# Modulation vectors from scaled weight pieces summed on VectorE, ScalarE and GpSimd, in place of TensorE products

## Chip, cores and metric

One core of one Trainium2 chip. The metric is the device time of one execution in microseconds, the median of several runs.

## The reference

Two layers of a diffusion backbone share a stream of 512 latent and 256 context tokens of width 1024. What matters here is the modulation: two conditioning vectors (latent and context) go through a matrix of 1024 x 6144 per layer, and the six parts of the result are shift, scale and gate of the mixer and of the FFN.

```python
m_lat = jnp.split((s_c @ mod_w[layer] + mod_b[layer])[:, None, :], 6, axis=-1)
m_ctx = jnp.split(s_cc @ mod_w[layer] + mod_b[layer], 6, axis=-1)
```

s_c and s_cc are the SiLU of the two conditioning vectors. Parts 0, 1, 2 are shift, scale and gate of the mixer, 3, 4, 5 those of the FFN. Layer 0 is the even layer: gated spatial MLP beside grouped-query attention, then a convolutional FFN. Layer 1 is the odd one: Conformer convolution beside latent attention, then an FFN of the latent tokens alone. In layer 1 the context needs only parts 0 and 1.

## The kernel before

One program, in float32. A weight slot is a tile of 128 x 2048. SP loads it to w_raw (`w_load`), ScalarE rounds it to w_hi (`round_hi`, L265), VectorE takes the rest to w_lo (`take_lo`, L271), and TensorE multiplies high with high, high with low and low with high, each slot in its turn. All rings have two buffers.

The stages in order: modulation of the first part and a norm ("pre0"); ten slots that project to the even mixer ("evz", L1237, L1454); attention; output projection; 22 slots of FFN ("ff0", `ffn_pe`, `ffn_act`, `ffn_dve`); its output; then the odd layer.

The modulation runs beside these. A piece is 128 rows x 2048 columns of mod_w, 1 MB. `m_products` (L349) multiplies it by the two conditioning columns, padded to 32, in four matmuls of 512 columns, one for each group of 32 output partitions of PSUM bank 6. Eight pieces make a block of 2048 outputs. The block is then copied to SBUF as rows (`m_rows`), turned to columns by four matmuls against sel (`m_turn`, L371) and added to the bias as modc (`m_columns`). There are six blocks. Block 0 comes first, with eight buffers. Blocks 1 and 2 (16 pieces) lie in slots 0 to 7 of the even stage, two in each, with turns in slots 5 and 9. Blocks 3 to 5 (24 pieces) lie in FFN slots 2 to 13, two in each, with a turn at the end of slots 5, 9 and 13. These 12 slots are a loop of three rounds, the others a loop or single.

The order on each engine around the change:

- TensorE in an even slot waits for w_lo, and from slot 2 for the copy of its PSUM banks two slots earlier. In an FFN slot it waits for w_lo and for `evac` of two slots earlier.
- VectorE in an even slot s: the mean of the squares of slot s - 1, if that was a q or k slot (0, 2, 3, 4, 5); take_lo of slot s + 1; the scaling by rstd (L1473); the copy of slot s out of PSUM (L1485). In an FFN slot: take_lo, taps copied, four taps of the convolution (L745), two products (L754).
- ScalarE in an FFN slot u: round_hi of slot u + 1, then when TensorE is done with slot u two activations (L710, L712), then SiLU (L716).
- GpSimd in the even stage: rstd by a power (L402) and, when L1473 is done, the rotary part in 12 instructions (L1021 to L1029). In the FFN it has nothing to do.
- SP: loads in program order; a load that has to wait for its buffer holds up those behind it.

Of the kernel before, what the change touches and what calls it, by code (L numbers as in the profile page):

```python
# [51 lines left out]
MODB = 3  # L52


def build(nc, x, ctx, cvec, wpack, modw, modb, normg, ffcw, rope_ev, rope_od, qkg, aln, wsT, bs,
          odcw, odcln, gcq, gckv, out):
    es = ExitStack()
    with es:
# [18 lines left out]
        m_raw = [at("m_raw0", R_MOD, [P, SLOT]), at("m_raw1", R_A + 57 * KIB, [P, SLOT])]  # L77
# [125 lines left out]
        m_landed = [sem(f"m_landed{i}") for i in range(2)]  # L203
        m_used = sem("m_used")
# [127 lines left out]
        M_ONE = 2 * KD  # L332

        def m_buffer(q):

            return 0 if q < KD + M_ONE else q % 2

        def m_loaded(q):

            return (q - KD if q < KD + M_ONE else (q - KD - M_ONE) // 2 + (0 if q % 2 else M_ONE)) + 1  # L340

        def m_load(sp, q, back):

            r = m_buffer(q)
            if q > KD:
                sp.wait_ge(m_used, q + 1 - back)
            sp.dma_start(m_raw[r][:, :], modw[q]).then_inc(m_landed[r], 16)
# [8 lines left out]
        def m_slots(pe, q, n, i=None):  # L356

            more = 0 if i is None else i
            if q % KD == 0:
                pe.wait_ge(m_row_ready, more + q // KD)  # L360
            for p in range(q, q + n):
                pe.wait_ge(m_landed[m_buffer(p)], more * 64 + 16 * m_loaded(p))
            for p in range(q, q + n):
                m_products(m_raw[m_buffer(p)], p % KD)

        def m_turn(pe, g, i=None):

            more = 0 if i is None else i
            pe.wait_ge(m_row_ready, more + (g + 1))
            for j in range(4):  # L370
                last = nc.tensor.matmul(PS[:, SELBANK, 384 + 8 * j:392 + 8 * j], m_row[:, j * P:(j + 1) * P],  # L371
                                        sel[:, :, :].rearrange("p g s -> p (g s)"), start=True, stop=True)
            last.then_inc(m_sel_ready, 1)

        def m_rows(dve, g, i=None):

            more = 0 if i is None else i
            dve.wait_ge(m_used, more * KD + KD * (g + 1))
            nc.vector.tensor_copy(m_row[:, :], PS[:, MODBANK, :]).then_inc(m_row_ready, 1)

        def m_columns(dve, g, i=None):

            more = 0 if i is None else i
            dve.wait_ge(m_sel_ready, more + (g + 1))
            layer, c0 = g // MODB, 16 * (g % MODB)
            cs = slice(c0, c0 + 16) if i is None else bass.ds(i * 16 + c0, 16)
            nc.vector.tensor_tensor(
                modc[:, layer, cs, :].rearrange("p (g j) s -> p g j s", j=4),
                PS[:, SELBANK, 384:416].rearrange("p (j g s) -> p g j s", g=4, s=2),
                modb_sb[:, layer, cs].rearrange("p (g j) -> p g j", j=4).unsqueeze(3).to_broadcast([P, 4, 4, 2]),  # L390
                ALU.add).then_inc(m_evac, 1)
# [101 lines left out]
        def out_pe(pe, st, n0, kt, tiles, before=None):  # L493
# [3 lines left out]
            for q, (s, j, h, k) in enumerate(out_ktiles(kt)):  # L497
# [16 lines left out]
                for qq, jj, kk, t in steps:  # L514
# [5 lines left out]
                    if q == 0 and before is not None and OUTB[t] == 7:  # L520
                        pe.wait_ge(m_evac, 2 * MODB)
# [147 lines left out]
        def ffn_pe(pe, st, n0, tok, q0, norm):  # L669


            def slot(ns, i=None, step=2):
                n = n0 + ns
                weights(pe, n, i, step)
                if ns >= 2:
                    pe.wait_ge(S(st, "evac"), (0 if i is None else i * step) + (ns - 1))

                def between(at):
                    if ns == 0:
                        pre_step(pe, norm, at, tok // P)  # L680
                    if q0 is not None and step == 4 and at == 3:
# [3 lines left out]
                feature_slot(ns, n, tok, between).then_inc(w_used, 1)  # L685
            slot(0)
            slot(1)
            rest = 2
            if q0 is not None:
                with pe.Fori(0, MODB) as i:  # L690
                    for ns in range(2, 6):
                        slot(ns, i, 4)
                rest += 4 * MODB
            with pe.Fori(0, (JF - rest) // 2) as i:
                slot(rest, i)
                slot(rest + 1, i)

        def ffn_act(act, st, layer, n0, tok, after):

            def slot(u, i, last=False):  # L700
# [3 lines left out]
                round_hi(act, n0 + u + 1, i=i)  # L704
                ii = 0 if i is None else i
# [10 lines left out]
                nc.scalar.activation(y[:, 0:tok], y[:, 0:tok], ACT.Silu).then_inc(S(st, "silu"), 1)  # L716
            slot(0, None)
# [8 lines left out]
        def ffn_dve(dve, st, layer, n0, tok, A, q0, after):  # L726
            def slot(u, i, last_slot=False, step=2):
# [3 lines left out]
                if q0 is not None and step == 4 and u == 5:  # L731
                    m_rows(dve, q0 // KD, i)
# [3 lines left out]
                if q0 is not None and step == 4 and u == 5:  # L736
                    m_columns(dve, q0 // KD, i)
# [19 lines left out]
            slot(0, None)  # L757
            slot(1, None)
            rest = 2
            if q0 is not None:  # L760
                with dve.Fori(0, MODB) as i:
                    for u in range(2, 6):
                        slot(u, i, step=4)
                rest += 4 * MODB
            with dve.Fori(0, (JF - 2 - rest) // 2) as i:
                slot(rest, i)
                slot(rest + 1, i)
            slot(JF - 2, None)
# [189 lines left out]
        def _(sp):  # L958
# [7 lines left out]
            m_load(sp, KD, 1)  # L966
            for k in range(N_EVZ):
                w_load(sp, EV0 + 2 + k)
                for q in range(KD + 2 * k + 1, min(KD + 2 * k + 3, KD + M_ONE)):
                    m_load(sp, q, 1)  # L970
            for n in range(EVO0 + 2, F10 + 3):
                w_load(sp, n)
            q = KD + M_ONE
            sp.wait_ge(S("eva", "qtr"), len(units(False)))
            m_load(sp, q, 1)
            m_load(sp, q + 1, 2)
            w_load(sp, F10 + 3)
            for u in range(2, 2 + 4 * MODB):
                w_load(sp, F10 + u + 2)
                if u + 1 < 2 + 4 * MODB:  # L980
                    m_load(sp, q + 2 * (u - 1), 2)
                    m_load(sp, q + 2 * (u - 1) + 1, 2)
            n = F10 + 4 + 4 * MODB
# [18 lines left out]
        def _(pool):  # L1002
# [37 lines left out]
            prenorm_pool(pool, "pre1", NT)  # L1040
            out_pool(pool, "ffo0", NT)
# [22 lines left out]
        def _(act):  # L1064
# [71 lines left out]
            ffn_act(act, "ff0", 0, F10, TOK, lambda: parts_0_1("ffo0", "ff0", JF, NT, A_ff))  # L1136
# [81 lines left out]
            ffn_act(act, "ff1", 1, F11, LAT, lambda: parts_0_1("ffo1", "ff1", JF, LT, A_ff_lat))  # L1218
# [6 lines left out]
        def _(pe):  # L1225
# [11 lines left out]
            for s in range(N_EVZ):  # L1237
# [579 lines left out]
```

## Time and profile before

| | |
|---|---|
| median of 3 runs | 2028.26 us (2028.02 to 2035.86) |
| the profiled execution: time | 2032.5 us |
| its span, first to last instruction | 2030.7 us |
| TensorE busy, matmul | 1839.5 us (91%) |
| VectorE busy | 977.6 us (48%) |
| ScalarE busy | 661.2 us (33%) |
| GpSimd busy | 161.0 us (8%) |
| mean granted TensorE clock | 0.962 of 2.4 GHz |

Busy time is the union of an engine's instructions. PE is TensorE, DVE VectorE, ACT ScalarE, POOL GpSimd, SP the queue that issues the loads. A row of a timeline gives start and length in us, engine, line, operation, output and inputs with their shapes, and in brackets the idle time ahead of it and who ended it.

### The profile page before, as it was taken

The page shows a single profiled execution, that of the slowest core. Times are in us where ns is not written, and L with a number is a line of the kernel's source. Part 1 is how long each engine was busy: PE and PEld are TensorE (multiplying, and loading weights), DVE is VectorE, ACT ScalarE, POOL GpSimd, SP SyncE. Part 2 cuts the span into 40 slices and gives each one's busy share as a digit, 9 for nine tenths or more (in the row PEclk, how much of TensorE's full clock was granted, in tenths as well). Part 3 has the DMA queues.
Part 4 walks back from the last instruction along what each step waited for, and adds up shares of the span by engine and source line. Part 5 has one row for each costly group of instructions (what it writes and reads, how often), then busy time and mean ns, then how long its engine had stood idle before and what let it go on. Part 6 is the DMA issues. An engine that isn't in the chain of part 4 may idle for free.

```text
span 2030.7 us, 25329 instructions
## 1 busy us (share of the span) xinstructions
PE 1839.5 (91%) x10166; PEld 1530.7 (75%) x10166; DVE 977.6 (48%) x1561; ACT 661.2 (33%) x1036; POOL 161.0 (8%) x179
## 2 busy tenths in 40 slices
PE   4899989999599999999999689779888979999997
PEld 2899879777488778887777579668776758888776
DVE  3333457744632322334443548768675454444454
ACT  3223146523421221222233422234344442332343
POOL 2235010000400000000000210101000020000000
PEclk8999989999799999999999799899999989999999
DMA  7444200011134433111121122010002212222221
GB/s 294 164 149 172 84 1 1 1 47 64 56 113 178 178 134 142 62 62 62 51 74 63 45 77 90 21 42 1 1 1 70 97 42 103 86 100 103 83 104 62
DMA packets 25227, 166.66 MB, mean 82 GB/s; under 512 B 3505, under 2 KB 4017, under 8 KB 5809
## 3 DMA queue, kind: packets, MB, share of 16 engines
q1 hardware_dynamic: 23264, 163.60, 22.0%
q10 hardware_dynamic: 1872, 1.82, 0.3%
q8 instruction: 62, 1.02, 0.2%
q14 instruction: 29, 0.23, 0.0%
HBM read 163.31 MB, written 2.10 MB: 81 GB/s over the span
## 4 chain that ended last, share of the span: by engine, by line
PE 78%; DVE 8%; issue 4%; DVEq 3%; ACT 3%; POOL 1%; DMA 1%; ACTq 0%; POOLq 0%; SPq 0%
PE PS L282 11%; PE PS L286 11%; PE PS L284 11%; PE PS L527 7%; PE PS L529 7%; PE PS L528 7%; PE PS L315 3%; PE PS L316 3%; PE PS L317 3%; PE PS L843 3%; PE PS L352 2%; DVEq L893 2%; PE PS L831 1%; DMA mod_raw<-modw 1%; DVE cat_od L1536 1%
## 5 line engine op out<-in xcount | busy, mean ns | idle before, releaser
L282 PE MATMUL PS<-HTh,w_hi 128*128 128x512 f32 (+1 forms) x1184 | 364.3, 360 | 5.5 <-DVE HTl L436 3.5
L286 PE MATMUL PS<-HTh,w_lo 128*128 128x512 f32 (+1 forms) x1184 | 362.9, 359 | 0.0
L284 PE MATMUL PS<-HTl,w_hi 128*128 128x512 f32 (+1 forms) x1184 | 361.5, 358 | 0.0
L271 DVE TENSOR_TENSOR w_lo<-w_raw,w_hi 128x2048 fp32r<-128x2048 f32 x103 | 236.7, 2299 | 122.7 <-ACT w_hi L265 115.1
L527 PE MATMUL PS<-w_hi,a_hi 128*128 128x512 f32 x680 | 275.4, 405 | 20.2 <-DVE a_lo L545 10.5
L528 PE MATMUL PS<-w_lo,a_hi 128*128 128x512 f32 x680 | 266.8, 392 | 0.0
L529 PE MATMUL PS<-w_hi,a_lo 128*128 128x512 f32 x680 | 266.7, 392 | 0.0
L282 PEld LDWEIGHTS PS<-HTh,w_hi 128*128 128x128 f32 x1184 | 196.9, 189 | 51.4 <-issue 10.1
L745 DVE SCALAR_TENSOR_TENSOR yb<-PS,cws,yb 128x511 f32<-128x511 f32 (+1 forms) x132 | 83.2, 658 | 294.8 <-ACTq L714 290.8
L286 PEld LDWEIGHTS PS<-HTh,w_lo 128*128 128x128 f32 x1184 | 196.9, 189 | 33.9
L284 PEld LDWEIGHTS PS<-HTl,w_hi 128*128 128x128 f32 x1184 | 195.7, 189 | 33.1
L265 ACT ACTIVATE w_hi<-w_raw 128x2048 fp32r<-128x2048 f32 x103 | 196.1, 1904 | 74.6 <-PE PS L317 38.5
L527 PEld LDWEIGHTS PS<-w_hi,a_hi 128*128 128x128 f32 x680 | 128.8, 189 | 63.3 <-issue 34.0
L315 PE MATMUL PS<-w_hi,HTh 128*128 128x256 f32 (+1 forms) x544 | 155.8, 286 | 7.3 <-POOLq L248 7.3
L710 ACT ACTIVATE yb<-PS,cws 128x512 f32<-128x512 f32 x44 | 34.3, 779 | 375.4 <-PE PS L286 375.4
L316 PE MATMUL PS<-w_lo,HTh 128*128 128x256 f32 (+1 forms) x544 | 153.9, 283 | 0.0
L317 PE MATMUL PS<-w_hi,HTl 128*128 128x256 f32 (+1 forms) x544 | 153.8, 283 | 0.0
L528 PEld LDWEIGHTS PS<-w_lo,a_hi 128*128 128x128 f32 x680 | 129.0, 190 | 29.0 <-issue 3.2
L529 PEld LDWEIGHTS PS<-w_hi,a_lo 128*128 128x128 f32 x680 | 128.7, 189 | 27.5
L654 POOL TENSOR_TENSOR rstd<-rstd,halfneg 128x1 f32<-128x1 f32 x20 | 22.7, 1135 | 1303.8 <-DVE rstd L616 1303.8
L315 PEld LDWEIGHTS PS<-w_hi,HTh 128*128 128x128 f32 x544 | 105.1, 193 | 20.9 <-issue 13.4
L316 PEld LDWEIGHTS PS<-w_lo,HTh 128*128 128x128 f32 x544 | 105.3, 193 | 0.0
(247 smaller groups left out, 2446.4 us busy)
## 6 DMA issues: line engine op xcount, KB each, us to landing
w_raw<-wpack SPq DMA_DIRECT2D x103, 1024.0 KB, 4.8
m_raw<-modw SPq DMA_DIRECT2D x40, 1024.0 KB, 4.9
mod_raw<-modw SPq DMA_DIRECT2D x8, 1024.0 KB, 19.4
X<-x SPq DMA_DIRECT2D x1, 2048.0 KB, 8.6
out<-X SPq DMA_DIRECT2D x4, 512.0 KB, 2.8
X<-ctx SPq DMA_DIRECT2D x1, 1024.0 KB, 10.8
alnb<-aln ACTq DMA_DIRECT2D x1, 512.0 KB, 3.6
csn<-rope_ev ACTq DMA_DIRECT2D x1, 256.0 KB, 3.8
```

Of the source, the lines that this page charges most:

```text
L265: nc.scalar.activation(w_hi[r][:, :], w_raw[r][:, :], ACT.Copy).then_inc(wh_ready, 1)
L271: nc.vector.tensor_tensor(w_lo[r][:, :], w_raw[r][:, :], w_hi[r][:, :].bitcast(F32), ALU.subtract).then_inc(wl_ready, 1)
L282: nc.tensor.matmul(o, wh, xh, start=start, stop=False)
L284: nc.tensor.matmul(o, wh, xl, start=False, stop=False)
L286: last = nc.tensor.matmul(o, wl, xh, start=False, stop=stop)
L315: nc.tensor.matmul(o, xh, w_hi[r][:, wc], start=k == 0, stop=False)
L316: nc.tensor.matmul(o, xh, w_lo[r][:, wc], start=False, stop=False)
L317: last = nc.tensor.matmul(o, xl, w_hi[r][:, wc], start=False, stop=k == KD - 1)
L527: nc.tensor.matmul(o, ah, w_hi[n % 2][:, wc], start=kk == 0, stop=False)
L528: nc.tensor.matmul(o, ah, w_lo[n % 2][:, wc], start=False, stop=False)
L529: last = nc.tensor.matmul(o, al, w_hi[n % 2][:, wc], start=False, stop=kk == kt - 1)
L745: last = nc.vector.scalar_tensor_tensor(out=y[:, a + dst:a + dst + n], in0=g[:, src:src + n], scalar=cws[u2][:, w:w + 1], in1=y[:, a + dst ...
```

## The change

Block 0 stays as it is. The other ten parts of 1024 outputs ("chunks") are computed from pieces of 128 x 1024, 0.5 MB: each is multiplied, partition by partition, by its conditioning value (sT) and added up over its eight pieces in m_acc, one accumulator for each stream; then one set of four matmuls with ones sums over the partitions (`m_sum`), and rows, turn and columns follow as before for 1024 outputs of both streams. Chunks 0 to 2 are done by VectorE in even slots 0 to 7 (`m_unit`), with sums in slots 3, 6 and 8. Chunks 3 to 9 are done in FFN slots 2 to 18: ScalarE makes the products (`m_scale`), GpSimd adds them (`m_add`), with sums in slots 5, 8, 11, 13, 15, 17 and 19. Chunks 3 to 5 have both streams, the context's product goes through one tile m_tmp. Chunks 6 to 9 have the latent's alone. There are three buffers for pieces. The FFN slots of layer 0 are written out instead of looped. The cut of the diff leaves out the buffers, the layout in memory and the loops:

```diff
+CHUNKS = [(0, 2), (0, 3), (0, 4), (0, 5)] + [(1, m) for m in range(6)]
+EV_CHUNKS = 3
+EV_UNITS = {0: (0, 3), 1: (3, 6), 2: (6, 8), 3: (8, 11), 4: (11, 14), 5: (14, 16), 6: (16, 19), 7: (19, 24)}
+EV_SUM = {3: 0, 6: 1, 8: 2}
+FF_UNITS = {2 + 3 * c + i: (24 + 8 * c + 3 * i, 24 + 8 * c + min(3 * i + 3, 8)) for c in range(3) for i in range(3)}
+FF_UNITS.update({11 + i: (48 + 4 * i, 52 + 4 * i) for i in range(8)})
+FF_SUM = {5: 3, 8: 4, 11: 5, 13: 6, 15: 7, 17: 8, 19: 9}
...
+        def m_load(sp, u):
+
+            if u >= 3:
+                sp.wait_ge(m_done, u - 2)
+            sp.dma_start(m_raw[m_buffer(u)][:, :], modu[u]).then_inc(m_landed[u % 3], 16)
...
+        def m_unit(eng, ops, u):
+
+            c, k = divmod(u, KD)
+            raw, acc = m_raw[m_buffer(u)], m_acc[0 if c < EV_CHUNKS else 1]
+            eng.wait_ge(m_landed[u % 3], 16 * (u // 3 + 1))
+            if k == 0 and c:
+                eng.wait_ge(m_summed, c)
+            for g in range(2 if CHUNKS[c][0] == 0 or CHUNKS[c][1] < 2 else 1):
+                if k == 0:
+                    ops.tensor_scalar(acc[g][:, :], raw[:, :], sT[:, k, g:g + 1], None, ALU.mult)
+                else:
+                    ops.scalar_tensor_tensor(out=acc[g][:, :], in0=raw[:, :], scalar=sT[:, k, g:g + 1], in1=acc[g][:, :],
+                                             op0=ALU.mult, op1=ALU.add)
+            eng.drain().then_inc(m_done, 1)
...
+        def m_scale(act, u):
+
+            c, k = divmod(u, KD)
+            raw, acc = m_raw[m_buffer(u)], m_acc[1]
+            act.wait_ge(m_landed[u % 3], 16 * (u // 3 + 1))
+            if k == 0:
+                act.wait_ge(m_summed, c)
+            if both(c):
+                act.wait_ge(m_done, u)
+                nc.scalar.activation((m_tmp if k else acc[1])[:, :], raw[:, :], ACT.Copy, scale=sT[:, k, 1:2])
+                act.drain()
+            nc.scalar.activation((raw if k else acc[0])[:, :], raw[:, :], ACT.Copy, scale=sT[:, k, 0:1])\
+                .then_inc(m_scaled, 1)
+
+        def m_add(pool, u):
+
+            c, k = divmod(u, KD)
+            raw, acc = m_raw[m_buffer(u)], m_acc[1]
+            pool.wait_ge(m_scaled, u - EV_CHUNKS * KD + 1)
+            if k:
+                nc.gpsimd.tensor_tensor(acc[0][:, :], acc[0][:, :], raw[:, :], ALU.add)
+                if both(c):
+                    nc.gpsimd.tensor_tensor(acc[1][:, :], acc[1][:, :], m_tmp[:, :], ALU.add)
+            pool.drain().then_inc(m_done, 1)
+
+        def m_sum(pe, c):
+
+            pe.wait_ge(m_done, KD * (c + 1))
+            pe.wait_ge(m_row_ready, c + 1)
+            for g in range(4):
+                last = nc.tensor.matmul(PS[32 * g:32 * g + 32, MODBANK, :], ones[:, 0:32],
+                                        m_acc[0 if c < EV_CHUNKS else 1][g // 2][:, g % 2 * 512:g % 2 * 512 + 512],
+                                        start=True, stop=True, tile_position=(0, 32 * g))
+            last.then_inc(m_summed, 1)
...
-                    if q0 is not None and step == 4 and at == 3:
-                        m_slots(pe, q0 + 2 * (ns - 2), 2, i)
-                    if q0 is not None and step == 4 and ns == 5 and at == 14:
-                        m_turn(pe, q0 // KD, i)
+                    if mods and ns in FF_SUM and at == 2:
+                        m_sum(pe, FF_SUM[ns])
+                    if mods and ns in FF_SUM and at == 13:
+                        m_turn(pe, FF_SUM[ns] + 1)
...
                 round_hi(act, n0 + u + 1, i=i)
+                if mods:
+                    for unit in range(*FF_UNITS.get(u, (0, 0))):
+                        m_scale(act, unit)
...
                 def between(step):
-                    if 2 * s < M_ONE and step in (8, 32):
-                        m_slots(pe, KD + 2 * s + step // 32, 1)
-                    if s in (5, 9) and step == 2:
-                        m_turn(pe, s // 4)
+                    if s in EV_SUM and step == 2:
+                        m_sum(pe, EV_SUM[s])
+                    if s in EV_SUM and step == (14 if s >= 8 else 32):
+                        m_turn(pe, EV_SUM[s] + 1)
...
                     last.then_inc(S("evz", "xn"), 1)
+                for u in range(*EV_UNITS.get(s, (0, 0))):
+                    m_unit(dve, nc.vector, u)
                 layer_norm(s, 3)
                 layer_norm(s, 4)
                 b = 3 * (s % 2)
```

## Rows read from the trace of the kernel before

**Rows 1.** Page, chain that ended last: share of the span by engine.
```profile
PE 78%; DVE 8%; issue 4%; DVEq 3%; ACT 3%; POOL 1%; DMA 1%; ACTq 0%; POOLq 0%; SPq 0%
```
**Rows 2.** Windows, even stage and first FFN: stretch, its length, busy time by engine, clock.
```profile
core 0: us, PE busy (x) PEld busy (x) DVE busy (x) ACT busy (x) POOL busy (x), PEclk, DMA share, GB/s
60.00:250.00 190.00, 190.00 (x1469) 170.12 (x1468) 67.50 (x128) 42.39 (x140) 55.54 (x66) 1.00 0.39 143
550.00:800.00 250.00, 248.20 (x1465) 198.62 (x1464) 78.70 (x113) 54.80 (x56) 3.19 (x2) 1.00 0.39 147
```
**Rows 3.** Timeline of TensorE in the even stage: start us, us, instruction.
```profile
60.46 0.28 PE L316 MATMUL PS<-w_lo,HTh 128*128 128x256 f32 x1
60.57 0.28 PE L317 MATMUL PS<-w_hi,HTl 128*128 128x256 f32 x1
60.78 1.07 PE L352 MATMUL PS<-m_raw,s 128*32 128x512 f32 x8
61.78 0.39 PE L315 MATMUL PS<-w_hi,HTh 128*128 128x256 f32 x1
```
**Rows 4.** Timeline of ScalarE in the FFN: the first activation of five slots.
```profile
698.18 0.78 ACT L710 ACTIVATE yb<-PS,cws 128x512 f32<-128x512 f32 x1 [12.68 <-PE PS L286]
717.19 0.78 ACT L710 ACTIVATE yb<-PS,cws 128x512 f32<-128x512 f32 x1 [12.68 <-PE PS L286]
737.10 0.78 ACT L710 ACTIVATE yb<-PS,cws 128x512 f32<-128x512 f32 x1 [13.58 <-PE PS L286]
...
814.03 0.78 ACT L710 ACTIVATE yb<-PS,cws 128x512 f32<-128x512 f32 x1 [13.58 <-PE PS L286]
830.99 0.78 ACT L710 ACTIVATE yb<-PS,cws 128x512 f32<-128x512 f32 x1 [10.63 <-PE PS L286]
```
**Rows 5.** Lines L447 and L585: count, ns min/median/max, first and last start, forms.
```profile
L447 POOL TENSOR_TENSOR HTl<-pre_tmp,HTh x16: 1267/1818/3772, 42.2 to 1651.0; 128x768 fp32r<-128x768 f32 x12, 128x512 fp32r<-128x512 f32 x4
...
L585 ACT ACTIVATE xn<-X,rstd x6: 1132/1140/1148, 525.1 to 1633.2; 128x1024 f32<-128x1024 f32 x6
```
**Rows 6.** Timeline of ScalarE, the rounding after a slot's activations.
```profile
721.62 1.90 ACT L265 ACTIVATE w_hi<-w_raw 128x2048 fp32r<-128x2048 f32 x1
```
**Rows 7.** Page, DMA issues: KB each, median us to landing.
```profile
m_raw<-modw SPq DMA_DIRECT2D x40, 1024.0 KB, 4.9
```
**Rows 8.** Lines L647 and L417, columns as in rows 5.
```profile
L647 DVE SCALAR_TENSOR_TENSOR X<-O,rstd,X x20: 1274/1278/1281, 516.2 to 2026.2; 128x1024 f32<-128x1024 f32 x20
...
L417 DVE TENSOR_SCALAR xn<-X,rstd x16: 744/744/754, 15.0 to 1634.6; 128x1024 f32<-128x1024 f32 x16
```
**Rows 9.** Timeline of VectorE in the even stage, between the copies of two slots.
```profile
136.57 1.89 DVE L1485 COPY Zq<-PS 128x512 f32<-128x512 f32 x3 [6.16 <-PE PS L317]
...
146.81 3.24 DVE L1473 SCALAR_TENSOR_TENSOR Zq<-Zq,rstd,qkgb 128x128 f32<-128x128 f32 x12
156.21 1.89 DVE L1485 COPY Zq<-PS 128x512 f32<-128x512 f32 x3 [6.16 <-PE PS L317]
```
**Rows 10.** Timeline of GpSimd, same slot: first and last of 12 instructions.
```profile
150.13 0.74 POOL L1021 TENSOR_TENSOR sA<-Zq,csn 128x256 f32<-128x256 f32 x1 [5.04 <-DVE Zq L1473]
...
158.41 0.76 POOL L1029 TENSOR_TENSOR Zq<-Zq,sB 128x256 f32<-128x256 f32 x1
```
**Rows 11.** Timelines of GpSimd and VectorE where they meet, and line L271.
```profile
51.87 3.77 POOL L447 TENSOR_TENSOR HTl<-pre_tmp,HTh 128x768 fp32r<-128x768 f32 x1 [1.40 <-ACT HTh L460]
...
99.18 0.76 POOL L1029 TENSOR_TENSOR Kt<-Kt,sB 128x256 f32<-128x256 f32 x1
...
99.30 2.78 DVE L271 TENSOR_TENSOR w_lo<-w_raw,w_hi 128x2048 fp32r<-128x2048 f32 x1
...
L271 DVE TENSOR_TENSOR w_lo<-w_raw,w_hi x103: 2280/2293/2778, 51.7 to 2006.1; 128x2048 fp32r<-128x2048 f32 x103
```
**Rows 12.** TensorE's first product of the even stage, and windows behind it.
```profile
55.89 0.55 PE L315 MATMUL PS<-w_hi,HTh 128*128 128x256 f32 x1 [7.26 <-POOLq L248]
...
57.00:60.00 3.00, 3.00 (x16) 3.00 (x16) 0.00 (x0) 1.91 (x1) 0.00 (x0) 0.50 1.00 384
60.00:63.00 3.00, 3.00 (x25) 2.03 (x24) 1.67 (x1) 0.00 (x0) 0.00 (x0) 0.98 0.43 104
```

More of the change, by code:

```diff
@@ new lines, in m_columns @@
+        def m_columns(dve, b):
+            dve.wait_ge(m_sel_ready, b + 1)
+            if b == 0:
+                nc.vector.tensor_tensor(
+                    modc[:, 0, 0:16, :].rearrange("p (g j) s -> p g j s", j=4),
+                    PS[:, SELBANK, 384:416].rearrange("p (j g s) -> p g j s", g=4, s=2),
+                    modb_sb[:, 0, 0:16].rearrange("p (g j) -> p g j", j=4).unsqueeze(3).to_broadcast([P, 4, 4, 2]),
+                    ALU.add).then_inc(m_evac, 1)
+            else:
+                layer, m = CHUNKS[b - 1]
+                for g in range(2):
+                    last = nc.vector.tensor_tensor(
+                        modc[:, layer, m * KD:(m + 1) * KD, g].rearrange("p (h j) -> p h j", j=4),
+                        PS[:, SELBANK, 384:400].rearrange("p (j s h) -> p s h j", s=2, h=2)[:, g],
+                        modb_sb[:, layer, m * KD:(m + 1) * KD].rearrange("p (h j) -> p h j", j=4), ALU.add)
+                last.then_inc(m_evac, 1)
@@ L716, in slot @@
                 nc.scalar.activation(y[:, 0:tok], y[:, 0:tok], ACT.Silu).then_inc(S(st, "silu"), 1)
+            if mods:
+                for u in range(JF):
+                    slot(u, None, u == JF - 1)
+                return
             slot(0, None)
@@ L730, in slot @@
                 take_lo(dve, n0 + u + 1, i, step)
-                if q0 is not None and step == 4 and u == 5:
-                    m_rows(dve, q0 // KD, i)
+                if mods and u in FF_SUM:
+                    m_rows(dve, FF_SUM[u] + 1)
                 nc.vector.tensor_copy(cws[u2][:, :],
@@ L735, in slot @@
                     .then_inc(S(st, "tap"), 1)
-                if q0 is not None and step == 4 and u == 5:
-                    m_columns(dve, q0 // KD, i)
+                if mods and u - 1 in FF_SUM:
+                    m_columns(dve, FF_SUM[u - 1] + 1)
+                if mods and u == max(FF_UNITS):
+                    dve.wait_ge(m_done, KD * len(CHUNKS))
                 if last_slot:
@@ L756, in slot @@
                 last.then_inc(S(st, "evac"), 1)
[L757 to L768, printed above, removed]
+            if mods:
+                for u in range(JF - 1):
+                    slot(u, None)
+            else:
+                slot(0, None)
+                slot(1, None)
+                with dve.Fori(0, (JF - 4) // 2) as i:
+                    slot(2, i)
+                    slot(3, i)
+                slot(JF - 2, None)
             slot(JF - 1, None, True)
@@ L1040, in _ @@
             prenorm_pool(pool, "pre1", NT)
+            for u in range(EV_CHUNKS * KD, KD * len(CHUNKS)):
+                m_add(pool, u)
             out_pool(pool, "ffo0", NT)
```

143 lines of the change are left out of this document (63 added, 80 removed).

## The prediction

> **What bounds the kernel now.** I read the chain of waits first: TensorE carries most of it [rows 1], so an edit is worth what it does to TensorE's order of work. The windows of the two stages that the change touches come next [rows 2]: TensorE is busy for 190.0 of 190 us in the even stage and 248.2 of 250 us in the first FFN, at full clock, with VectorE, ScalarE and GpSimd mostly idle. So a TensorE instruction removed there shortens the kernel by its whole length, as long as nobody else becomes late. The timelines give the lengths. In the even stage the last product before a piece starts at 60.57 and the next one after it at 61.78; without a piece that step is 0.12 (60.46 to 60.57), so one 2048-column piece (eight records of L352) costs 1.09 us [rows 3]. In the FFN the first activation of a slot marks the end of TensorE's slot: 19.01 us apart with two pieces (698.18 to 717.19), 19.91 with a turn as well, 16.96 without either [rows 4]: two pieces 2.05 us, a turn 0.90.
>
> **The change, part by part.** *Removed from TensorE:* 16 pieces and 2 turns in the even stage, 16 x 1.09 + 2 x 0.90 = 19.2 us; 24 pieces and 3 turns in the FFN, 12 x 2.05 + 3 x 0.90 = 27.3 us. *Added:* a sum over the partitions has the form of one piece (four 32-column matmuls of 512 columns), so 3 x (1.09 + 0.90) = 6.0 us and 7 x (1.03 + 0.90) = 13.5 us. If nothing waited, that would be 13.2 us less in the even stage, 13.8 in the FFN, 27.0 together. The first eight pieces stay as they are. Bytes are the same; each transfer is half as large. SP issues each half piece behind the end of the addition of three pieces earlier, and the next weight load behind those; they are asked for a slot ahead, so this is hidden. The unrolled FFN slots cost nothing: before, slots in the loop and out of it are both 16.96 apart.
>
> *The FFN: ScalarE and GpSimd as a chain.* For chunks 3 to 5 both streams are needed, and there is one m_tmp: m_scale waits (m_done) until GpSimd has added the piece before. ScalarE's product of 1024 columns takes 1.14 us, two with a drain 2.35. The GpSimd addition of 1024 columns isn't in the trace; 768 columns take 1.82 and 512 take 1.27 (median and minimum of L447), so 2.14 ns per column more gives 2.36, and two with a drain and hand-over 4.95 [rows 5]. Bounds: 1.82 (no slower than 768 columns) and 2.7 (if part of VectorE's conversion falls on it). A piece with additions therefore takes 7.3 us, the first of a chunk (no additions) 2.65. Behind the waiting ScalarE stand its slot's two activations, for which VectorE and then TensorE wait. From the first activation to the end of the next rounding ScalarE's slot takes 6.33 us (717.19 to 723.52) [rows 4, 6]. Take TensorE's end of slot 1 as zero. ScalarE: rounding ends 6.3; slot 2 (first piece and two with additions, 12.3) 18.6; slot 3 (2 x 7.3 + 2.35 = 16.95) 18.6 + 6.33 + 16.95 = 41.9; slot 4 (two pieces, 9.65) 41.9 + 6.33 + 9.65 = 57.9; GpSimd's last additions 62.8. TensorE enters slot 5 at 50.9 and reaches the sum two steps later, at 53.0, where it waits for all eight pieces: a stall of 9.8. Slot 5 then ends at 79.7 and the next two chunks repeat it from there: 79.7 + 6.33 + 12.3 = 98.3 is under slot 6's end plus 2; ScalarE's later slots end at 102.9 and 118.9, GpSimd's at 123.8, TensorE is at the sum at 115.7: 8.1. Twice. Stalls: 9.8 + 8.1 + 8.1 = 26.0. With 1.82 us per addition the same working gives 12, with 2.7 it gives 36. Chunks 6 to 9 need one stream: no m_tmp, four products of 1.14 per slot; only the fourth piece waits for a transfer (an addition, then under the 4.9 us that 1 MB takes [rows 7]), so ScalarE is through some 10 us after its rounding, 16 against a TensorE slot of 17. Cost 0, bounds 0 and 3.
>
> *The even stage: VectorE.* One scalar_tensor_tensor of 1024 columns from SBUF takes 1.28, two with a drain 2.54; a chunk's first piece uses tensor_scalar, 0.74 each, 1.48 [rows 8]. In a slot after a q or k slot VectorE already runs a round trip: from its copy (136.57) over ScalarE's squares, the mean and the weight's low part to the end of the scaling by rstd (146.81 + 3.24) it is 13.5 us, and the next copy waits for TensorE at 156.21 [rows 9]. The new pieces go between, ahead of the copy: 13.5 + 6.5 (slot 3), + 7.6 (slot 4), + 5.1 (slot 5), 59.7 us together. TensorE's three slots are 19.64 - 2.18 = 17.46 each, with sum and turn 2.0, so it reaches the sum in slot 6 at 54.8 and waits 4.9. On top comes the port. GpSimd's rotation, 12 instructions of 0.71 from 150.13 to 159.17 [rows 10], begins exactly where the new pieces begin. An addition of GpSimd that started under VectorE's w_lo took 3.77 against 1.82, and a w_lo that started under a rotation 2.78 against 2.29: whoever comes second waits for the whole other instruction [rows 5, 11]. If each of the 16 VectorE instructions of the eight pieces waits for one rotation instruction, 16 x 0.71 = 11.3 more: the stall lies between 4.9 and 16.2. I take 13, nearer the upper end, since both colliding rows show a full wait. For the third chunk VectorE's five pieces in slot 7 (12.7 us, behind a conversion) end 0.7 to 5 us after TensorE reaches slot 8's sum; I take 2.5.
>
> *The clock.* Idle time of 7.26 us was followed by about 4 us of work at 1.2 GHz (granted 0.50 in 57 to 60 us, 0.98 from 60 on) [rows 12], which loses 2.1 us. Four stalls of 8 us and over: 2.1 in the even stage, 6.3 in the FFN; bounds 0 and 14 in all.
>
> The sum: even stage -13.2 + 13 + 2.5 + 2.1 = +4.4; FFN -13.8 + 26.0 + 6.3 = +18.5; together +22.9 us. The profiled execution has a span of 2030.7 and a time of 2032.5, the median of the runs is 2028.3; 2028.3 + 22.9 = 2051.
>
> The rule in the Trainium skill that speaks against this change is in "GPSIMD Engine Reference", section 4.1 (Engine selection): elementwise work belongs on VectorE, since GpSimd is about two times slower with two inputs. The trace agrees and goes further: 1.82 us for 768 columns [rows 5] against VectorE's 2.29 for 2048 [rows 11]. By the page's 4497 ns for 2048 columns an addition of 1024 would be estimated at 2.3 us and the sum would be 1 us lower. "SBUF — State Buffer", section "Who interferes with whom", says that the port is an exclusive lock, taken by VectorE only with two SBUF inputs or in its two-port modes. By that the FFN's taps, which read PSUM and one SBUF tile, are free of it, and my sum has nothing for them; the collisions of [rows 11] agree with the lock.
>
> **The rivals.** *Faster: the waits stay hidden.* 27.0 us less, 2001. Its point is ScalarE's and GpSimd's chain per chunk: with additions of about 1.4 us or less the first sum is not late. The trace has 1.27 already for 512 columns, which speaks against it. *One stage only stalls.* FFN alone as worked out: -13.2 + 18.5 = +5, 2034. Even stage alone: +4.4 - 13.8 = -9, 2019. Both are within 0.5%. That VectorE's two-operand work really overlaps the rotation (lower ends: even stage -7.6, and 1.82 us additions with a lower clock loss: FFN 0) would give 2021. *Much slower: the port counts in the FFN too.* If the taps (four instructions, 2.4 us a slot) also wait for an addition of 2.36 in nine slots, up to 21 more, so 2072 with the central values and 2090 with the upper ones. For it: the last additions of each slot do run under the taps. Against: VectorE's copy from PSUM at 156.21 ran under the rotation and took 1.89, the same as the one at 136.57 [rows 9, 10].
>
> **How the numbers follow.** Forecast (both stages stall) 0.70; much slower 0.10; one stage or neither stalls in full, within 0.5%, 0.14; waits hidden, faster, 0.06. A measurement of this kernel tells about 0.5% (10 us) from no change. The forecast's own bounds are 2021 (lower ends) and 2070 (upper ends of additions, port and clock, +42); the range leaves out some 10 in 100 at each side, the lowest ends of both stages together among them: 2027 to 2072. Slower by over 0.5% is above 2038: 0.79; within: 0.14; faster: 0.07.
>
> **What would show it.** Right: L352 is left with 64 records; TensorE idle of 8 to 10 us ahead of the sum in FFN slots 5, 8 and 11, released by GpSimd, and of 5 to 16 us in even slot 6, released by VectorE; half clock after each; FFN slots without sums still 16.96. GpSimd additions of 2.2 to 2.5 us. Wrong: ScalarE waits for no addition, or GpSimd's 1024 columns take under 1.5 us, or TensorE stays at 190 of 190 us in the even stage.

## The result, and the profile after

The changed kernel takes 2049.82 us (median of 4 runs, 2048.52 to 2052.19) against 2030.55 for the kernel before on the same chip: 1.0093 times, with a 95% interval of 1.0067 to 1.0118. That is 19.3 us more, in an interval of 14 to 24. The prediction said 22.9 more and 2051. The profiled execution has a span of 2047.1 us and a time of 2048.84.

The two profiled executions, cut at the same instructions (from the start to the first product of the even stage; from there to the spatial-gating matmuls; from the first activation of FFN slot 1 to that of slot 21):

| us | start | even stage | between | FFN | rest | span |
|---|---|---|---|---|---|---|
| before | 55.9 | 196.4 | 331.0 | 367.9 | 1079.5 | 2030.7 |
| after | 56.5 | 195.6 | 331.7 | 385.6 | 1077.7 | 2047.1 |

So the whole loss is in the FFN (+17.7). The even stage comes out level (-0.8). The other three stretches, which both kernels run alike, differ by 0.5 in sum.

The page shows the same in its chain that ended last (shares of the span by engine; before in [rows 1]) and in its first line (busy us, share, instructions):

```profile
PE 1818.3 (89%) x9966; PEld 1530.4 (75%) x9966; DVE 1060.1 (52%) x1629; ACT 749.3 (37%) x1116; POOL 368.7 (18%) x249
...
PE 61%; DVE 10%; issue 9%; POOLq 5%; ACT 5%; DVEq 4%; POOL 4%; DMA 1%; ACTq 1%; SPq 0%
```

TensorE's share of the chain falls from 78% to 61%. GpSimd and its queue, 1% before, now have 9%.

Windows of the two stages, columns as in [rows 2]; the kernel before has 180.00 and 270.00 us of TensorE in these two stretches, at clock 1.00:

```profile
60.00:240.00 180.00, 169.10 (x1319) 161.93 (x1318) 125.18 (x167) 42.55 (x141) 92.53 (x66) 0.97 0.35 120
560.00:830.00 270.00, 243.83 (x1368) 206.42 (x1367) 81.64 (x117) 119.64 (x115) 124.37 (x52) 0.95 0.36 125
```

TensorE is idle for 10.9 us in the first and 26.2 us in the second. Its timeline has the places. Each row is the sum of a chunk (the first one a product of slot 6), with the idle time ahead of it in brackets. L371 and L399 are the drains at the end of a piece in `m_unit` (VectorE) and `m_add` (GpSimd):

```profile
166.12 0.39 PE L324 MATMUL PS<-w_hi,HTh 128*128 128x256 f32 x1 [1.71 <-DVE w_lo L280]
175.04 1.94 PE L406 MATMUL PS<-m_acc,ones 128*32 128x512 f32 x8 [7.94 <-DVEq L371]
216.76 1.07 PE L406 MATMUL PS<-m_acc,ones 128*32 128x512 f32 x8 [1.25 <-DVEq L371]
646.26 1.94 PE L406 MATMUL PS<-m_acc,ones 128*32 128x512 f32 x8 [9.55 <-POOLq L399]
709.37 1.94 PE L406 MATMUL PS<-m_acc,ones 128*32 128x512 f32 x8 [8.67 <-POOLq L399]
771.93 1.94 PE L406 MATMUL PS<-m_acc,ones 128*32 128x512 f32 x8 [7.95 <-POOLq L399]
```

The three FFN stalls were forecast at 9.8, 8.1 and 8.1 and are 9.55, 8.67 and 7.95. The one in even slot 6 is 9.65 (1.71 + 7.94) where 13 stood, that of slot 8 1.25 where 2.5 stood. Where the row says 1.94 for the sum instead of 1.07, TensorE is at half clock after the stall. The windows from 642 on show it (the clock is the third figure from the end). A mean of 0.58 over 648 to 652 is half clock for about 3.4 of the 4 us, so TensorE works for some 5.1 us at half clock after this stall:

```profile
642.00:648.00 6.00, 1.74 (x8) 0.20 (x8) 3.63 (x7) 3.19 (x4) 4.16 (x2) 0.50 0.09 23
648.00:652.00 4.00, 4.00 (x17) 3.33 (x14) 2.63 (x3) 3.45 (x3) 0.00 (x0) 0.58 0.47 136
652.00:656.00 4.00, 4.00 (x25) 3.49 (x24) 0.00 (x0) 1.15 (x1) 2.71 (x2) 1.00 0.85 354
```

Now the chain that feeds those sums. The timeline of ScalarE, slots 2 to 5:

```profile
583.81 0.78 ACT L765 ACTIVATE yb<-PS,cws 128x512 f32<-128x512 f32 x1 [10.63 <-PE PS L295]
...
592.56 1.15 ACT L385 ACTIVATE m_tmp<-m_raw,sT 128x1024 f32<-128x1024 f32 x1 [0.16 <-POOLq L399]
593.79 1.15 ACT L387 ACTIVATE m_raw<-m_raw,sT 128x1024 f32<-128x1024 f32 x1
599.90 1.15 ACT L385 ACTIVATE m_tmp<-m_raw,sT 128x1024 f32<-128x1024 f32 x1 [4.96 <-POOLq L399]
601.12 1.15 ACT L387 ACTIVATE m_raw<-m_raw,sT 128x1024 f32<-128x1024 f32 x1
602.18 0.76 ACT L765 ACTIVATE yb<-PS,cws 128x512 f32<-128x512 f32 x1
...
625.60 0.76 ACT L765 ACTIVATE yb<-PS,cws 128x512 f32<-128x512 f32 x1
...
641.33 0.76 ACT L765 ACTIVATE yb<-PS,cws 128x512 f32<-128x512 f32 x1
...
665.44 0.78 ACT L765 ACTIVATE yb<-PS,cws 128x512 f32<-128x512 f32 x1 [4.87 <-PE PS L295]
```

Between the two L385 lies one unit: 599.90 - 592.56 = 7.34 us, of which ScalarE waits 4.96 for GpSimd's additions (worked out: 7.3 and 4.95). The slots' first activations come 18.4, 41.8 and 57.5 us after that of slot 1; the prediction's recurrence (each end worked out from the one before) had 18.6, 41.9 and 57.9. None of the three waits for TensorE any more (the first and the last row, with brackets, are those that do): ScalarE is late for TensorE, not TensorE for ScalarE. The additions themselves, from the groups by line (columns as in [rows 5]), with VectorE's additions of the even stage and the FFN's taps below:

```profile
L396 POOL TENSOR_TENSOR m_acc<-m_acc,m_raw x49: 2344/2395/3478, 595.0 to 915.3; 128x1024 f32<-128x1024 f32 x49
L398 POOL TENSOR_TENSOR m_acc<-m_acc,m_tmp x21: 2337/2392/2421, 597.4 to 769.5; 128x1024 f32<-128x1024 f32 x21
L369 DVE SCALAR_TENSOR_TENSOR m_acc<-m_raw,sT,m_acc x42: 1275/1571/1771, 66.0 to 215.4; 128x1024 f32<-128x1024 f32 x42
...
L806 DVE SCALAR_TENSOR_TENSOR yb<-PS,cws,yb x132: 471/749/751, 568.1 to 1908.0; 128x511 f32<-128x511 f32 x88, 128x255 f32<-128x255 f32 x44
```

An addition takes 2.39 us; the estimate was 2.36. VectorE's piece instructions do stretch, from 1.28 to a median of 1.57, but not to 1.28 + 0.71. The timelines of both engines in slot 4 show how they share; VectorE first, then GpSimd:

```profile
143.23 3.23 DVE L1538 SCALAR_TENSOR_TENSOR Zq<-Zq,rstd,qkgb 128x128 f32<-128x128 f32 x12
146.38 9.23 DVE L369 SCALAR_TENSOR_TENSOR m_acc<-m_raw,sT,m_acc 128x1024 f32<-128x1024 f32 x6
155.73 1.89 DVE L1552 COPY Zq<-PS 128x512 f32<-128x512 f32 x3
...
146.55 2.91 POOL L1082 TENSOR_TENSOR sA<-Zq,csn 128x256 f32<-128x256 f32 x1 [5.20 <-DVE Zq L1538]
149.43 1.72 POOL L1083 TENSOR_TENSOR sB<-Zq,csn 128x256 f32<-128x256 f32 x1
151.11 1.73 POOL L1084 TENSOR_TENSOR Zq<-Zq,csn 128x256 f32<-128x256 f32 x1
152.80 1.73 POOL L1085 TENSOR_TENSOR Zq<-Zq,csn 128x256 f32<-128x256 f32 x1
```

Six instructions take 9.23 us instead of 7.6. GpSimd's first instruction starts under VectorE's first and takes 2.91 us; VectorE's first two are through at 148.86, unstretched. From then on the rotation's instructions, 0.71 apart before [rows 10], are 1.69 apart, up to VectorE's last piece: the engines take turns, one instruction each. VectorE loses 1.6 us over its six, GpSimd 2.2 us in its first and about 1.0 us in each of the next four.

### The profile page after: what moved, and what is told of

Same layout as the page of the kernel before. It is cut to its first block, busy times and chain, and to the rows that moved or that the text cites. A ratio compares the mean times of both kernels' runs of the same rounds, so it can differ in the third digit from the quotient of the medians.

```text
span 2047.1 us, 25079 instructions
## 1 busy us (share of the span) xinstructions
PE 1818.3 (89%) x9966; PEld 1530.4 (75%) x9966; DVE 1060.1 (52%) x1629; ACT 749.3 (37%) x1116; POOL 368.7 (18%) x249
## 4 chain that ended last, share of the span: by engine, by line
PE 61%; DVE 10%; issue 9%; POOLq 5%; ACT 5%; DVEq 4%; POOL 4%; DMA 1%; ACTq 1%; SPq 0%
PE PS L581 7%; PE PS L291 7%; PE PS L295 7%; PE PS L293 7%; PE PS L583 7%; PE PS L582 7%; POOLq L399 5%; PE PS L902 3%; PE PS L324 2%; POOL m_acc L398 2%; PE PS L325 2%; PE PS L326 2%; DVEq L952 2%; PE PS L890 1%; DMA mod_raw<-modw 1%
## 5 line engine op out<-in xcount | busy, mean ns | idle before, releaser
L396 POOL TENSOR_TENSOR m_acc<-m_acc,m_raw 128x1024 f32<-128x1024 f32 x49 | 121.6, 2481 | 190.0 <-ACT m_raw L387 187.4
```

What stands on the lines that cost most here:

```text
L396: nc.gpsimd.tensor_tensor(acc[0][:, :], acc[0][:, :], raw[:, :], ALU.add)
```

## The experiments

Theory: TensorE's waits in the FFN come from one m_tmp, which chains ScalarE to GpSimd; that in the even stage comes from the place of VectorE's new pieces (between the scaling by rstd and the copy) and, for a part, from the port shared with GpSimd ("the port" is short for this: two-input instructions of the two engines wait for each other). The rivals: GpSimd's additions slow other work of the FFN, or are too much in themselves; the pieces are too much for VectorE wherever they stand. All ratios are to the kernel before, run beside each kernel.

**A second m_tmp.** The wait is not removed, but given a buffer more.

```diff
-        m_tmp = at("m_tmp", R_A + 50 * KIB, [P, D])
+        m_tmp = [at("m_tmp0", R_A + 50 * KIB, [P, D]), at("m_tmp1", R_A + 44 * KIB, [P, D])]
...
-                act.wait_ge(m_done, u)
+                act.wait_ge(m_done, u - 1)
```

(and m_tmp[k % 2] in m_scale and m_add)

> The changed kernel with two tiles m_tmp used in turn, so ScalarE waits for the addition two pieces earlier instead of one. Nothing else differs: the same products, the same additions. Theory (the hand-over through one m_tmp serialises ScalarE and GpSimd): in a slot with three pieces ScalarE needs 9.6 us for products instead of 17.0, GpSimd's last addition of a chunk ends within 1 us of TensorE's arrival at the sum, the three idle stretches of 8 to 10 us in FFN slots 5, 8 and 11 and the half clock behind them are gone, the FFN takes 31 us less: 2018 us. Rival (GpSimd's rate or its share of the port is the limit, whoever waits for whom): its additions are as many and as long as before, the stalls stay within 2 us of what they are: 2045 to 2050 us.

2016.04 us, 0.9919 [0.9903, 0.9936]; even stage 195.6, FFN 351.3 against 385.6. The window of the FFN, and the one wait for GpSimd that ScalarE has left in slot 3:

```profile
560.00:830.00 270.00, 269.64 (x1573) 231.60 (x1572) 106.94 (x136) 135.18 (x131) 143.28 (x59) 1.00 0.42 148
...
612.76 1.15 ACT L385 ACTIVATE m_tmp<-m_raw,sT 128x1024 f32<-128x1024 f32 x1 [2.73 <-POOLq L399]
```

In the same 270 us GpSimd does more of its additions than before (143.28 against 124.37 us busy), and TensorE is idle for 0.36 us. So it wasn't the additions' own length that held TensorE, nor anything that they slow down: it was that ScalarE could not run ahead of them. Of the 34.3 us of difference 26.2 are idle time; the other 8.1 I put down to the slow clock behind it, since three times 5.1 us at half clock lose 7.7.

**One addition less per piece.** The other way to shorten the unit.

```diff
-                if both(c):
-                    nc.gpsimd.tensor_tensor(acc[1][:, :], acc[1][:, :], m_tmp[:, :], ALU.add)
```

> The changed kernel without the addition of the context's product for chunks 3 to 5 (the context's sums are left out): GpSimd's part of a piece falls from 4.95 to 2.55 us, one m_tmp as before. It probes from what size of addition on the chain decides. By the recurrence GpSimd ends a chunk at 51.5 us where TensorE reaches the sum at 53.0, so no stall: the FFN takes 351 to 353 us from the first activation of slot 1 to that of slot 21, as with two tiles, 2016 us. Rival (a fixed cost of the hand-over counts, not the addition): stalls of more than 3 us stay.

2017.88 us in a single run; FFN 352.0. Here ScalarE still waits for GpSimd at each piece, but for one addition instead of two. The timeline of GpSimd in slot 3:

```profile
593.45 2.40 POOL L396 TENSOR_TENSOR m_acc<-m_acc,m_raw 128x1024 f32<-128x1024 f32 x1 [37.64 <-ACT m_raw L387]
598.45 2.40 POOL L396 TENSOR_TENSOR m_acc<-m_acc,m_raw 128x1024 f32<-128x1024 f32 x1 [2.59 <-ACT m_raw L387]
```

One unit is 5.0 us (598.45 - 593.45), the chain has room, and no idle time is left on TensorE. It is the sum of the two engines' times in a unit that decides.

**One addition more.** The same chain, made longer.

```diff
                     nc.gpsimd.tensor_tensor(acc[1][:, :], acc[1][:, :], m_tmp[:, :], ALU.add)
+                    nc.gpsimd.tensor_tensor(m_tmp[:, :], m_tmp[:, :], m_tmp[:, :], ALU.add)
```

> The changed kernel with a third GpSimd addition for each piece of chunks 3 to 5 (m_tmp onto itself, when it is no longer needed), 2.4 us more for each of 21 pieces. Theory (ScalarE waits out every addition but those at a slot's end): the same recurrence with 7.4 in place of 4.95 us gives stalls of 22, 18 and 18 us in place of 9.8, 8.1 and 8.1: 32 us more than the changed kernel, 2082 us. Rival (the clock or a transfer sets the stalls): the time stays at 2050 to 2055 us.

2076.48 us, 1.022 [1.0199, 1.024]: 5.5 us under what I expected. FFN 412.9, 27.3 more than the changed kernel. Timelines of GpSimd (the three additions) and TensorE (the two waits of one chunk):

```profile
592.47 2.39 POOL L396 TENSOR_TENSOR m_acc<-m_acc,m_raw 128x1024 f32<-128x1024 f32 x1 [38.12 <-ACT m_raw L387]
594.82 2.40 POOL L398 TENSOR_TENSOR m_acc<-m_acc,m_tmp 128x1024 f32<-128x1024 f32 x1
597.17 1.89 POOL L399 TENSOR_TENSOR m_tmp<-m_tmp 128x1024 f32<-128x1024 f32 x1
...
638.28 1.01 PE L291 MATMUL PS<-HTh,w_hi 128*128 128x512 f32 x2 [6.24 <-DVE w_lo L280]
...
654.37 1.94 PE L407 MATMUL PS<-m_acc,ones 128*32 128x512 f32 x8 [12.03 <-POOLq L400]
```

The added instruction reads one tile twice and takes 1.89 us, not 2.40; that is why the time was overestimated. In the recurrence a first stall grows by five additions and the later two by four each: with 1.89 us they are 19.3, 15.7 and 15.7; measured are 18.3 (6.24 + 12.03), 14.8 and 14.9. So the same working holds at 2.4, 4.8 and 6.7 us of GpSimd in a unit, to within 1.0 us a stall: none, 26.2 and 48.0 us of idle time.

**The pieces ahead of the round trip.** In the even stage the new pieces are moved from behind the scaling by rstd to the top of the slot, ahead of the mean and w_lo, where VectorE waits for nothing; SP asks for their data ahead of the weights.

```diff
             for s in range(N_EVZ):
                 layer_norm(s, 0)
+                for u in range(*EV_UNITS.get(s, (0, 0))):
+                    m_unit(dve, nc.vector, u)
...
                     last.then_inc(S("evz", "xn"), 1)
-                for u in range(*EV_UNITS.get(s, (0, 0))):
-                    m_unit(dve, nc.vector, u)
```

> The changed kernel with VectorE's new pieces in the even stage moved from between the rstd scaling and the copy out of PSUM to the start of each slot, beside ScalarE's squares; SP asks for the next half pieces ahead of the next weight slot. The same instructions. Theory (the pieces lie in the round trip copy, squares, mean, scaling, copy, which is longer than TensorE's slot): the round trip is back under 17.5 us, TensorE's idle of 1.7 and 7.9 us around slot 6 and the half clock after it are gone, 12 us less than the changed kernel: 2037 us. Rival (VectorE simply has too much work, or the port is too contended): the sum of its work is the same, the stall stays: 2048 to 2051 us.

2045.28 us, 1.0063 [1.0047, 1.008]: 4.5 us under the changed kernel, where 12 were expected. The even stage is 191.6. No wait at a sum of this stage is left, but there is a new one at the turn behind the second sum. Timelines of TensorE and VectorE, and GpSimd's rotation below (instructions 4, 5 and 8 of the twelve):

```profile
183.85 1.87 PE L417 MATMUL PS<-ident,m_row 128*128 128x4 f32 x8 [7.35 <-DVE m_row L427]
...
166.47 3.25 DVE L1540 SCALAR_TENSOR_TENSOR Zq<-Zq,rstd,qkgb 128x128 f32<-128x128 f32 x12 [6.45 <-POOL rstd L456]
...
150.98 1.74 POOL L1085 TENSOR_TENSOR Zq<-Zq,csn 128x256 f32<-128x256 f32 x1
152.68 1.72 POOL L1082 TENSOR_TENSOR sA<-Zq,csn 128x256 f32<-128x256 f32 x1
...
157.76 2.86 POOL L1085 TENSOR_TENSOR Zq<-Zq,csn 128x256 f32<-128x256 f32 x1
...
164.16 2.27 POOL L456 TENSOR_TENSOR rstd<-rstd,halfneg 128x12 f32<-128x12 f32 x1 [0.18 <-issue]
```

VectorE waits 6.45 us for rstd, which GpSimd computes only when it is through with the slot's rotation. That took 9.0 us before [rows 10]; under VectorE's pieces it takes 15.1 (148.86 to 163.98). GpSimd's own round, from one scaling over rotation and power to the next, is 21 us, longer than TensorE's slot of 17.5. So the port's real price here is GpSimd's, not VectorE's, and a wait through GpSimd took the place of the one removed.

**The rotation left out.** The changed kernel, and the early pieces, each without GpSimd's 12 instructions (L1082 to L1090).

> The changed kernel without GpSimd's 12 rotation instructions in each of the five q and k slots (the rotary part is left out). It measures the port. Theory (VectorE's pieces wait for GpSimd, 0.3 to 0.5 us an instruction): VectorE's scalar_tensor_tensor of 1024 columns takes 1.28 us everywhere instead of up to 1.77, and TensorE's idle before the even stage's second sum falls from 7.9 + 1.7 us by 4.0 to 5.6 us in all, which is the bare length of the round trips. Rival (the pieces' own length makes the whole stall, the collisions fall into idle time): the idle stays at 9.6 us.

> The pieces at the start of each slot, and the rotation left out as well. In the run with the pieces moved alone TensorE still waited 7.35 us in slot 6, now for the rows of the second sum. Theory (stretched by VectorE's pieces, GpSimd's rotation, then its power, then VectorE's scaling make a round trip of 21 us, longer than TensorE's slot of 17.5): without the rotation this trip is gone, TensorE has no idle over 1 us between its first product and the end of the even stage, which takes 183 to 184 us. Rival (VectorE's own work is too long in either order): the idle of 7 us stays.

2046.47 and 2040.07 us, each in a single run; even stage 191.0 and 181.9. VectorE's line, TensorE's wait at the second sum (both from the kernel with late pieces), and the window of the even stage with early pieces:

```profile
L369 DVE SCALAR_TENSOR_TENSOR m_acc<-m_raw,sT,m_acc x42: 1273/1280/1285, 66.5 to 210.2; 128x1024 f32<-128x1024 f32 x42
...
171.10 1.94 PE L406 MATMUL PS<-m_acc,ones 128*32 128x512 f32 x8 [6.06 <-DVEq L371]
...
60.00:235.00 175.00, 175.00 (x1370) 167.86 (x1370) 123.27 (x181) 42.47 (x140) 20.48 (x6) 1.00 0.38 129
```

Without the rotation every piece instruction takes 1.28 us and the stall falls from 9.65 to 6.06. Those 3.6 us, a little under the 4.0 to 5.6 expected, are the port's whole part in it; the 1.25 us ahead of slot 8's sum are gone as well. Most of the stall is the place of the pieces. With both gone, TensorE has no idle time at all and the stage takes 181.9, 14.5 less than before: this is the full worth of the removed TensorE work.

**Both waits eased.** Second m_tmp and early pieces together.

> The two edits together. If the two stages lose independently, the gains add: 31 + 12 us less than the changed kernel, 2006 us, which is 1.2% under the kernel before, as the TensorE products taken out give (27 us with both stages free of stalls). If a third cost is hidden behind the stalls (ScalarE's longer slots with four pieces each, the unrolled code, the clock), the time stays above 2012 us.

2009.76 us, 0.9895 [0.9878, 0.9911], between the 2006 expected and the 2012 named as the sign of a third cost. The stages don't touch each other: even stage 192.0 (191.6 with early pieces alone), FFN 351.7 (351.3 with the second m_tmp alone). What is missing from 2006 is in the even stage, where the turn's wait of 7.3 us is still there.

**Other spreads of the pieces over the slots.** First with late pieces (and the second m_tmp): fewer in the slots behind q and k slots, more in the others.

```diff
-EV_UNITS = {0: (0, 3), 1: (3, 6), 2: (6, 8), 3: (8, 11), 4: (11, 14), 5: (14, 16), 6: (16, 19), 7: (19, 24)}
-EV_SUM = {3: 0, 6: 1, 8: 2}
+EV_UNITS = {0: (0, 5), 1: (5, 8), 2: (8, 12), 3: (12, 14), 4: (14, 15), 5: (15, 16), 6: (16, 20), 7: (20, 24)}
+EV_SUM = {2: 0, 6: 1, 8: 2}
```

> Two tiles m_tmp, and in the even stage VectorE's pieces spread by the room that each slot has, in the place where the change has them: 5, 3, 4 in slots 0 to 2, then 2, 1, 1 in the slots with the long round trip, 4 and 4 in slots 6 and 7; the first sum in slot 2. The same instructions. By the round trips (13.5 us plus 2.5 to 3.1 a piece against 17.5) VectorE is never more than 3 us behind: no idle of TensorE in the even stage, 183 to 185 us from its first product to the next stage in place of 195.6. With the FFN as in the run with two tiles 2004 us. If the even stage's loss came from the total of VectorE's work rather than from where it lies, the stage stays at 195.

A miss: 2019.84 us, 0.9929 [0.9912, 0.9946], even stage 199.1 and not 183 to 185. TensorE's waits at the first and the last of its three sums:

```profile
99.71 1.94 PE L406 MATMUL PS<-m_acc,ones 128*32 128x512 f32 x8 [5.38 <-DVEq L371]
...
218.50 1.91 PE L406 MATMUL PS<-m_acc,ones 128*32 128x512 f32 x8 [4.50 <-DVEq L371]
```

I had moved the first sum into slot 2, ahead of the end of slot 1's pieces. And slot 6 had a fourth piece, which with a late start of that slot (VectorE waited 3.10 and 1.56 us for rstd in slots 5 and 6, where the changed kernel has no such wait) put slot 7's work back: its w_lo starts at 203.55 us, in the changed kernel at 199.83, so that slot 7's four pieces end later than five did. The stall at slot 6 did shrink, to 2.17. Then the spread with early pieces, and with the turns in mind:

```diff
+EV_UNITS = {0: (0, 4), 1: (4, 8), 2: (8, 11), 3: (11, 13), 4: (13, 15), 5: (15, 16), 6: (16, 20), 7: (20, 24)}
+EV_SUM = {2: 0, 6: 1, 8: 2}
...
-                    if s in EV_SUM and step == (14 if s >= 8 else 32):
+                    if s in EV_SUM and step == {2: 32, 6: 46, 8: 14}[s]:
```

> Two tiles m_tmp, the pieces at the start of each even slot, and 4, 4, 3 pieces in slots 0 to 2, 2, 2 and 1 in slots 3 to 5, 4 and 4 in slots 6 and 7; the first sum in slot 2, the second sum's turn at step 46 of slot 6 in place of 32. The run that spread the pieces in their old place put the first sum ahead of the end of slot 1's pieces (5.4 us idle) and left 2.2 and 4.5 us before the other sums; here slot 1's pieces end before TensorE's slot 1 does. GpSimd's trip (rotation, power, scaling: 14.7 us and about 1.0 for each colliding VectorE instruction) stays at 17 to 19 us in slots 3 to 5, against 21 with three pieces. Theory: idle of TensorE in the even stage under 2 us in all, the stage takes 183 to 186 us in place of 192.0, the time is 2003 us (6 to 8 under the run with both edits). If the port's collisions cost the same wherever the pieces lie, the stage stays at 190 or over and the time at 2010.

2011.23 us, 0.9893 [0.9873, 0.9913], even stage 190.7: no faster than both_fixed, and not the 183 to 186 expected. The wait at the second turn was down to 1.38 us, but the first one had it now:

```profile
109.17 1.87 PE L417 MATMUL PS<-ident,m_row 128*128 128x4 f32 x8 [4.14 <-DVE m_row L427]
```

Last, the first turn moved to the slot's end too ({2: 46, 6: 46, 8: 14}):

> The run before this one (two tiles, pieces early and spread) with the first sum's turn in slot 2 at step 46 in place of 32. There TensorE stood 4.14 us before that turn, waiting for VectorE's copy of the rows, which stands behind three pieces and the next weight's low part, and ran 3.4 us or more at half clock afterwards. Theory: 14 steps (5.1 us) later the rows are there, the idle and its half clock are gone, the even stage takes 184 to 186 us in place of 190.7, the time is 2005 us. If the wait only moves to the next slot (its low part or the next copy is late instead), the stage stays at 189 or over.

2005.8 us, 0.9866 [0.9849, 0.9882], even stage 184.1, FFN 352.0. This version is faster than both kernels, by 27 us against the kernel before (2032.66 beside it) and by 44 against the changed one. The window of its even stage, and from the view of waits the one for the turns (total, times, longest, in us):

```profile
60.00:240.00 180.00, 176.25 (x1375) 168.40 (x1374) 135.15 (x181) 43.83 (x144) 92.32 (x66) 1.00 0.37 126
...
PE PS L417 <- DVE m_row L427: 1.4, 1, 1.4
```

## Why the prediction was right, point by point

*What bounds the kernel.* Right. TensorE had no idle time in either stage, so what it waits for newly was added to the time, and where the waits were taken away the removed work came back as time: -14.5 in the even stage (without the rotation; 13.2 worked out) and -16.6 in the FFN (13.8 worked out).

*The FFN's chain.* Right in mechanism and size. 7.34 us a unit (7.3), the first chunk's slot ends within 0.4 us, stalls 26.2 in all (26.0), and three kernels with another chain moved it as the recurrence says. The estimate for the addition, from the two shorter forms of [rows 5], was off by 0.03. A second buffer alone removes the stalls. Two things in the working were wrong without moving the sum. The comparison of 98.3 with slot 6 sets a chunk's first pieces behind slot 5's end; they lie ahead of slot 5's activations and are through there in time (the row at 665.44 waits 4.87 us for TensorE). And an addition of 2.25 us, half of the 4497 ns, would make the recurrence some 3 us lower, not 1.

*The FFN's sum.* Forecast +18.5, measured +17.7, but by two errors that offset each other. The removed work was worth 2.8 more than worked out (below, left open), and the clock cost 8.1 for three stalls, not 6.3. In slot 5, from the sum at 646.26 to the slot's end at 665.44 are 19.2 us, where two_tmp takes 16.8 (634.37 to 651.19). [rows 12] gave 2.1 each, from about 4.2 us at half clock; by the windows above it lasts some 5.1 us here, which is 2.6 each. Why it lasts longer no run shows.

*Four products per slot in chunks 6 to 9.* Cost 0 as said, but by little. The fourth waits for its transfer, as the timeline of ScalarE has it, and is through before TensorE's slot ends, in this slot by 0.30 us:

```profile
842.53 1.15 ACT L387 ACTIVATE m_raw<-m_raw,sT 128x1024 f32<-128x1024 f32 x1 [5.73 <-DMA m_raw<-modu]
843.99 0.78 ACT L765 ACTIVATE yb<-PS,cws 128x512 f32<-128x512 f32 x1 [0.30 <-PE PS L295]
```

*The even stage.* Forecast +4.4, measured -0.8. The term that was most mis-sized is the port: 16 times 0.71 = 11.3 us, of which I took 8. Measured: 1.6, 1.6 and 0.75 us of stretch in slots 3, 4 and 5, together 4.0, and 3.6 at the sum. The pieces' place alone was put at 4.9 and is 6.06. So the stall is 9.65, inside the bounds (4.9 to 16.2), but I took the upper part of them by two rows that show one collision each, and misread one [rows 11]: w_lo took 2.78 instead of 2.29, which is 0.49 more and not the 0.76 of the whole rotation instruction. In a stream of back-to-back instructions on both sides VectorE waited 0.29 us in the median and 0.49 at most for instructions of 0.71: it comes second only by what is left of GpSimd's. That who comes second waits was right; that it waits for the whole other instruction was not. What the prediction didn't count is GpSimd's side, about 1.0 us for each of its instructions in such a stream. It is hidden in the changed kernel and decides as soon as the pieces move (the 6.45 us above). At slot 8 it was 1.25 for 2.5.

The Trainium skill ("SBUF — State Buffer", section "Who interferes with whom") calls the port an exclusive lock and says, of VectorE's two-port modes, that the first to issue keeps it for its whole instruction. The alternation agrees in kind: one engine waits while the other runs. The length doesn't quite: 1.28 and 0.71 would make 1.99 us for one instruction of each, and they are 1.69 apart. The section doesn't say who gets the port when both engines have a queue; here they took turns.

*The rivals.* "Waits stay hidden" is refuted by the changed kernel, yet its 2001 is what late_turns nearly reaches (2005.8) with the waits taken out. "One stage only" is refuted by the stall of 9.65 us in the even stage, though its time comes out level: -0.8 lies between that rival's -13.2 and the +4.4 of the forecast. "The port counts in the FFN too" is refuted: the taps take 471/749/751 ns (minimum, median, maximum), against 472/749/752 in the kernel before at L745, though additions run under them. Where the FFN does have collisions it is GpSimd that loses: w_lo stays at 2.29 us, and an addition that starts under it takes 3.48 instead of 2.39, four times in chunks 6 to 9, without making TensorE wait:

```profile
834.80 3.48 POOL L396 TENSOR_TENSOR m_acc<-m_acc,m_raw 128x1024 f32<-128x1024 f32 x1 [7.85 <-ACT m_raw L387]
```

*The total.* Worked out +22.9; the spans differ by 16.4 (even stage -0.8, FFN +17.7, rest -0.5) and the medians by 19.3. The error is mostly in the even stage, 5.2 us: the stall at slot 6 was 3.4 shorter than worked out and that at slot 8 1.3, the removed work was worth 1.3 more, and the slow clock cost some 0.7 more (what is left of the stage's sum). That 2049.82 lies so near 2051 is in part luck: the forecast was set on a median before of 2028.3, and beside the changed kernel it was 2030.55.

## What to carry to other kernels

When work is moved from the bounding engine to a pair of idle ones, cost the hand-over as a recurrence per unit (both engines' times added where one buffer links them, the longer of the two where there are two), and follow it through the slots: it gave the stalls here to within 1.0 us, and one tile of 4 KB a partition turned a loss of 1% into a gain of 0.8%. Put the new work where its engine waits for nothing, and then look at the next round trip that runs through the same engines, here the power behind the rotation: each time the pieces were moved in the even stage another wait came up, until the turns were moved as well. Price a shared port from a stream, not from a single collision, and for both engines.

## What the runs showed that I had not expected

VectorE and GpSimd, both with two-input streams in SBUF, alternate one for one once both have a queue: 1.69 us for a pair of 1.28 and 0.71, so the short instructions more than double. GpSimd's power on 12 columns took 4.24 us where it started under VectorE's w_lo (early_units, 141.26 us) against 2.27 alone. An addition of GpSimd with the same tile as both inputs took 1.89 us where two tiles took 2.39.

Left open: FFN slots of the changed kernels without stall, sum or turn take 16.64 us in some cases and 16.96 in others, where the kernel before has 16.96 in and out of its loop. This is the 2.8 us by which the FFN of two_tmp is better than worked out. The difference isn't a wait but is spread over the slot: the three products of a step take 1.04 us in the one kind of slot and 1.06 in the other, 16 times. It isn't the code of the slot either, since both_fixed, with the same FFN code, has 16.96 in slots 2 to 4 where two_tmp has 16.64. No run was made for it, and the cause stays open. The prediction named 16.96 in all slots without sums as a sign of being right; that sign failed.
